# State updates of the HGRN chunks: one matmul bank and one update per step, against four banks and all updates in a row

**Profile.** One profiled execution on the slowest core, in us unless ns is written; L12 is line 12 of the kernel. 1 busy time (PEld: TensorE's weight loads), 2 busy tenths in 40 slices (PEclk: granted clock), 3 DMA queues, 4 the chain that ended last, 5 costly groups with the idle time before them and its releaser, 6 DMA issues.

```text
span 7836.2 us, 78158 instructions; the slowest of 8 cores (7801.7 to 7836.2 us)
## 1 busy us (share of the span) xinstructions
PE 3610.6 (46%) x26098; PEld 2291.5 (29%) x26098; DVE 2227.6 (28%) x4578; ACT 1397.2 (18%) x3240; POOL 256.3 (3%) x371
## 2 busy tenths in 40 slices
PE   0000136646646646565564646464646562343254
PEld 0000024424424424233342323242323231332243
DVE  0000233443343343433323232323232322022013
ACT  0000012222222122222222222222222111111121
POOL 1111000000000000000000000000000000000010
PEclk9999997757757757576675757575757575556556
DMA  6575853314314314141221313030303034844763
GB/s 84 51 85 51 177 159 124 115 61 144 97 58 144 94 61 128 35 137 51 94 100 55 109 36 123 33 124 21 120 28 112 33 100 66 76 83 145 52 113 117
DMA packets 472358, 704.00 MB, mean 90 GB/s; under 512 B 226417, under 2 KB 354641, under 8 KB 469922
## 3 DMA queue, kind: packets, MB, share of 16 engines
q1 hardware_dynamic: 287826, 558.48, 24.4%
q0 software_dynamic: 184144, 140.54, 12.8%
HBM read 791.46 MB, written 80.22 MB: 111 GB/s over the span
## 4 chain that ended last, share of the span: by engine, by line
DMA 31%; PE 28%; DVE 19%; issue 10%; ACT 8%; another core or an unknown queue 3%; DVEq 1%; POOL 1%; ACTq 0%; SPq 0%; POOLq 0%
PE ps L389 26%; DMA wslot<-scr_fi 6%; DMA scr_fi<-w_ffn_in 5%; DMA Vb<-cv 4%; DMA wslot<-scr_fo 3%; DVE Pb L745 3%; ACT Pb L402 3%; DMA KT<-ck 2%; DMA wslot<-w_ada 2%; DVE rden L751 2%; DMA Vb<-ck 2%; DMA scr_fo<-w_ffn_out 2%; PE ps L393 1%; DMA scr_tm<-w_in 1%
## 5 line engine op out<-in xcount | busy, mean ns | idle before, releaser
L389 PE MATMUL ps<-hm,wslot 128*128 128x256 bf16 (+1 forms) x9216 | 1234.7, 297 | 669.9 <-DMA wslot<-scr_fm 162.0
L389 PEld LDWEIGHTS ps<-hm,wslot 128*128 128x128 bf16 x9216 | 934.5, 109 | 970.7 <-issue 811.4
L389 PE MATMUL ps<-Pb,Vb 128*64 128x256 bf16 x864 | 328.7, 380 | 1179.2 <-DVE Pb L745 1179.2
L402 ACT ACTIVATE Pb<-ps 128x256 bf16<-128x256 f32 x864 | 320.7, 371 | 1606.1 <-PE ps L389 1606.0
L389 PE MATMUL ps<-wslot,hm 128*128 128x384 bf16 x1632 | 464.4, 445 | 169.3 <-ACT hm L402 65.1
L745 DVE TENSOR_TENSOR Pb<-Pb,mstrip 128x256 bf16<-128x256 bf16 x864 | 243.1, 281 | 1010.7 <-ACT Pb L402 1010.5
L389 PEld LDWEIGHTS ps<-Pb,Vb 128*64 128x64 bf16 x864 | 110.6, 128 | 1390.1 <-issue 1390.1
L393 PE MATMUL ps<-ident,cin 17*128 17x17 f32 x8 | 1.0, 262 | 844.9 <-POOL epsb L499 844.9
L389 PE MATMUL ps<-actT,wslot 128*128 128x256 bf16 (+1 forms) x3168 | 352.0, 272 | 66.1 <-DMA wslot<-scr_fo 65.2
L1048 DVE TENSOR_TENSOR actT<-ps,et 128x256 bf16<-128x256 f32 (+1 forms) x396 | 162.4, 410 | 753.1 <-PE ps L389 669.3
L389 PE MATMUL ps<-Pb,onesb 128*64 128x256 bf16 x864 | 352.6, 408 | 0.0
(11 more groups left out here) (202 smaller groups left out, 4296.9 us busy)
## 6 DMA issues: line engine op xcount, KB each, us to landing
wslot<-scr_fi SPq DMA_DIRECT2D x396, 512.0 KB, 4.5
wslot<-scr_fo SPq DMA_DIRECT2D x144, 704.0 KB, 5.6
wslot<-scr_tm SPq DMA_DIRECT2D x108, 768.0 KB, 5.2
wslot<-scr_fm SPq DMA_DIRECT2D x72, 768.0 KB, 4.4
wslot<-w_ada SPq DMA_DIRECT2D x96, 512.0 KB, 5.7
wslot<-scr_wo SPq DMA_DIRECT2D x72, 512.0 KB, 3.3
scr_fi<-w_ffn_in POOLq DMA_DIRECT2D x88, 256.0 KB, 4.5
Vb<-cv POOLq DMA_DIRECT2D x32, 576.0 KB, 7.3
```

The source lines that it names most:

```text
L389: P.op("pe", lambda e: e.matmul(out, lhsT, rhs, start=start, stop=stop, skip_group_check=True), reads=reads, writes=[bank])
L402: return e.activation(out, in_, func, scale=scale, **kw)
```

**Starting point.**

| | us |
|---|---|
| time, median of 3 runs | 7830.09 (7827.65 to 7842.78) |
| profiled execution, its own time | 7837.72 |
| its span on the slowest core | 7836.2 |
| PE busy | 3610.6 (46%) |
| PE weight loads busy | 2291.5 (29%) |
| VectorE (DVE) busy | 2227.6 (28%) |
| ScalarE (ACT) busy | 1397.2 (18%) |
| mean granted TensorE clock, all cores | 0.70 to 0.704 of full speed |

**Reference program.**

```python
def step(S, inp):
    qc, lfc, kc, vc = inp
    b = jnp.cumsum(lfc, axis=2)
    ...
    o = jnp.einsum('bhts,bhsv->bhtv', a, vc) + jnp.einsum('bhtk,bhkv->bhtv', qc * jnp.exp(b), S)
    b_last = b[:, :, -1:, :]
    S = jnp.exp(b_last[:, :, 0, :])[..., None] * S + jnp.einsum('bhsk,bhsv->bhkv', kc * jnp.exp(b_last - b), vc)
    return S, o
```

**Change tried.** Each chunk's state addition gets a PSUM bank of its own (4, 5, 6, 3), and all 24 of these matmuls are recorded in one step. The queries' matmuls of chunk 0 form the next step. Then one step holds all twelve VectorE operations of the four updates: the decay is now done in place in `Sst`, and the bf16 states behind chunks 0 to 2 go to `Sb3`, that behind chunk 3 to `Sbf`. The queries' matmuls of chunks 1 to 3 follow in one step each, reading `Sb3`. `Stmp` is gone. The step count `n_hg` goes from 9 to 11 per tile.

```diff
-    Stmp = sb("Stmp", [64, 6, 64])
-    B_Stmp = Buf("Stmp")
+    Sb3 = sb("Sb3", [64, GP - 1, 6, 64], BF16)
+    B_Sb3 = [Buf("Sb3_%d" % g) for g in range(GP - 1)]
...
+            pbanks = [4, 5, 6, 3]
             for g in range(G):
+                bk = pbanks[g]
                 for h in range(6):
-                    mm(ps[0:64, 6, h * 64:(h + 1) * 64], Khz[:, g, h * 64:(h + 1) * 64], Vh[:, j, h * 64:(h + 1) * 64], h == 0, True,
-                       [B_Khz, B_Vh[j]], PB[6])
+                    mm(ps[0:64, bk, h * 64:(h + 1) * 64], Khz[:, g, h * 64:(h + 1) * 64], Vh[:, j, h * 64:(h + 1) * 64], h == 0, True,
+                       [B_Khz, B_Vh[j]], PB[bk])
+            yield
+            for h in range(6):
+                mm(ps[:, 7, h * 64:(h + 1) * 64], Qz[:, (h * G) * 128:(h * G + 1) * 128], Sbf[:, l, h, :], False, False,
+                   [B_Qz, B_Sbf[l]], PB[7])
+            yield
+            for g in range(G):
+                bk = pbanks[g]
+                ebl = sap(eb, g * C + C - 1, [[6 * 128, 64], [128, 6], [0, 64]])
+                pv = ps[0:64, bk, 0:384].rearrange("p (h v) -> p h v", h=6)
+                vop(lambda e, ebl=ebl: e.tensor_mul(Sst[:, l, :, :], Sst[:, l, :, :], ebl), [B_S[l], B_eb], [B_S[l]])
+                if g < G - 1:
+                    vop(lambda e, g=g, pv=pv: e.tensor_add(Sb3[:, g, :, :], Sst[:, l, :, :], pv), [B_S[l], PB[bk]], [B_Sb3[g], PB[bk]])
+                else:
+                    vop(lambda e, pv=pv: e.tensor_add(Sbf[:, l, :, :], Sst[:, l, :, :], pv), [B_S[l], PB[bk]], [B_Sbf[l], PB[bk]])
+                vop(lambda e, pv=pv: e.tensor_add(Sst[:, l, :, :], Sst[:, l, :, :], pv), [B_S[l], PB[bk]], [B_S[l], PB[bk]])
+            yield
+            for g in range(1, G):
                 for h in range(6):
-                    mm(ps[:, 7, h * 64:(h + 1) * 64], Qz[:, (h * G + g) * 128:(h * G + g + 1) * 128], Sbf[:, l, h, :], False, False,
-                       [B_Qz, B_Sbf[l]], PB[7])
-                ebl = sap(eb, g * C + C - 1, [[6 * 128, 64], [128, 6], [0, 64]])
-                vop(lambda e, ebl=ebl: e.tensor_mul(Stmp[:, :, :], Sst[:, l, :, :], ebl), [B_S[l], B_eb], [B_Stmp])
-                vop(lambda e: e.tensor_add(Sbf[:, l, :, :], Stmp[:, :, :], ps[0:64, 6, 0:384].rearrange("p (h v) -> p h v", h=6)),
-                    [B_Stmp, PB[6]], [B_Sbf[l], PB[6]])
-                vop(lambda e: e.tensor_add(Sst[:, l, :, :], Stmp[:, :, :], ps[0:64, 6, 0:384].rearrange("p (h v) -> p h v", h=6)),
-                    [B_Stmp, PB[6]], [B_S[l], PB[6]])
+                    mm(ps[:, 7, h * 64:(h + 1) * 64], Qz[:, (h * G + g) * 128:(h * G + g + 1) * 128], Sb3[:, g - 1, h, :], False, False,
+                       [B_Qz, B_Sb3[g - 1]], PB[7])
                 yield
...
-                n_hg = (nt // 128) * 9
+                n_hg = (nt // 128) * 11
```

**After the run.** New time over old: 1.0169, so slower.

The changed kernel takes 7971.34 us (median of 10 runs, 7934.52 to 8015.64) against 7835.36 us (median of 10, 7816.88 to 7884.45) before. The ratio is 1.0169, 95% interval 1.0138 to 1.0201: slower, by about 132 us at that ratio. The forecast of 7960 us, range 7910 to 8000, holds it.

What follows compares the result with a forecast made beforehand. Attention's serial chain, with no work ahead, was taken as the bound: 5.9 us lost per tile at the row against 1.7 saved, net 4.2 over 32 tiles, 134 us, giving 7960 us, range 7910 to 8000.

Steps and rivals of the forecast that it cites:

- The cut dependence costs almost nothing: State matmuls waiting for the state add: TensorE waited 5.8 us over the whole span, so cutting this gains almost nothing.
- The term: HGRN chunks in attention before the change: 0.43 us lost per chunk, 1.7 us per tile, 54 us in all.
- the way to the other side: VectorE drains the row beside matmuls TensorE was waiting to issue: 54 us saved, 7776 us; chance of faster 0.03.
- The row puts 7.8 us between two mask products: 0.21 + 11 x 0.65 + 0.47: VectorE's queue in attention: twelve dependent state operations put the next mask product 7.8 us behind instead of 1.95.
- 5.9 us lost per tile, 32 tiles, 188 us: Attention's chain at the row: the delayed mask product loses 5.9 us per tile while TensorE waits, over 32 tiles.
- Steps and pairing count nothing: Interleave of HGRN with attention: eleven instead of nine steps cover some blocks worse, others better; counted as nothing.
- Nothing gives it back: TensorE in attention already runs at half clock and moves next to no DMA data, so nothing offsets the loss.

Runs made afterwards that it cites:

- The other pair with equal TensorE order: Changed kernel's banks and early state matmuls, nine steps per tile as before the change: one row of twelve VectorE operations, 7916.78 us, against four rows of three, 7788.19 us.

**Why the prediction was right.**

The main cause: the change records the twelve VectorE operations of a tile's four state updates in one row. VectorE takes its queue in order, so attention's next mask product waits behind them, and TensorE and ScalarE wait for that product. Two mask products stand 7.84 us apart there instead of 1.95. With nine of those twelve operations moved behind the query matmuls of their own chunks, and nothing else changed, the kernel took 7806.89 us in place of 7971.34, and its attention and HGRN stages ("mixing stages", from the first HGRN matmul to the output projection, 16 per core) 2282.7 us in place of 2416.2. The kernel before has 2301.5 us there. The Trainium skill, PSUM — Partial Sum Buffer, section "Engine vs sequencer instructions", calls VectorE's queue a strict FIFO and says that matmuls start in program order. The trace agrees: in block 8 an exponential was done at 6424.00 us and its mask product began at 6429.99, right behind the row.

The steps of the forecast, one by one:

- *The cut dependence costs almost nothing.* As a wait of the state matmuls, right: 5.8 us before over the whole span. But decoupling the state matmuls from the updates is worth more than that wait. It also frees VectorE's adds from waiting for the matmuls of their own step, for which the forecast took 1.7 us per tile, or 54 us, as lost before. With own banks and early state matmuls, and rows of three in the old nine steps per tile, the mixing stages were 61 us shorter than before and the kernel took 7788.19 us, ratio 0.9909 (0.9874 to 0.9943). The term was right within 7 us, and so was the way to the other side that the forecast named (7776 us, if nothing were held back).
- *The row puts 7.8 us between two mask products: 0.21 + 11 x 0.65 + 0.47.* Right: 7.84 us.
- *5.9 us lost per tile, 32 tiles, 188 us.* About right where a row stands in attention, too large as what the row in one piece costs. The two kernels that differ in the row alone, cut into four pieces or not, have the same mask products in the same order, so that they can be compared one by one. Around the row they stand 173 us closer when it is cut, in 30 of the 32 tiles: 5.8 us each. In the two others, in block 2, the row comes after the last mask product of attention, where none waits for it. The forecast left out that the pieces cost something as well: 27 us in 20 places at a head's end, where a reciprocal of 1.75 us already takes VectorE's idle time, and 13 us behind attention's last mask product. What is left is the 134 us (2416.2 less 2282.7) by which the stages grow with the row in one piece, 4.2 us per tile. The other pair with equal TensorE order gives 135 us (2375.3 less 2240.6).
- *Steps and pairing count nothing.* Wrong. With four rows of three in both, the 11 steps per tile give 2282.7 us and the 9 steps 2240.6 us: +42 us. In the kernel with one bank they gave +23 us (7860.4 us, ratio 1.0017, 0.9993 to 1.0041). In that kernel one of the added steps also parted an add from its matmuls, which gave back an estimated 18 us, so the two figures do not contradict each other. The cost is HGRN's last steps, left over when attention is through. From the last mask product to the output projection it is 9, 8 and 8 us in blocks 1, 4 and 7 with 11 steps and four rows of three, against 0.7 us with 9 steps; in block 2 it is 13.8 against 6.2, and in block 3 the reverse, 0.7 against 8.0. Over the 16 stages these tails are 95 us against 48.
- *Nothing gives it back.* Right: outside the mixing stages a core took 5507.9 us before and 5506.1 after (medians of eight), and the granted clock was 0.51 and 0.52 of full speed in the last such stage, nearly all of it at the lower level (1.2 GHz).

The way from the kernel before to the changed one has three measured steps: -61 us (banks and early matmuls), +42 (steps and pairing on top of that) and +134 (the row in one piece), +115 us in all. That they add up is no test, since each is measured from where the last one ended. With steps and pairing first it is +23, -42 and +134, so the share of the first two depends on their order; that of the row was measured with either number of steps. The forecast had -54, 0 and +188, in sum 134. The mechanism and the sign of the two large terms were right; but that the total came out so near is luck. A row term 54 us too large as a net cost and a term of 42 us for steps and pairing, put at nothing, nearly cancelled, and the slowest core's time holds some 21 us that are no part of the sum.

The median time rose by 136 us (7835.36 to 7971.34), 21 us more than the mixing stages. The median core of the profiled run rose by 114 us (7808.4 to 7922.6); the slowest core stood 53 us above that median after and 28 us before. What makes the slowest core stand out was not tried and stays open.

**What to carry to other kernels.**

Where a serial chain (here matmul, exponential, mask, matmul) crosses an engine, what counts is how long a row of foreign work stands between two of its operations there, not the engine's busy share (28% before and after). Work that fits the idle gap is free (three operations end 1.98 us behind a mask product, in a step of 1.95 to 2.27 us), and twelve in one row cost the chain the rest. Where the chain's own work fills the gap, as at a head's end here, even three cost 1.0 to 1.8 us. Decoupling a recurrence by banks is worth having only if its updates are still handed out in pieces of that size; and when the number of steps of an interleave changes, look at what is left over at the end of each block.

**What was not expected of the hardware.**

A VectorE operation that waits for the one before it starts 0.10 us after that one has ended. One that does not wait starts 0.08 us before the end. The same operation shows both in the changed kernel. The decay of the state, `Sst<-Sst,eb`, behind a mask product that it does not need, starts at 6422.36, with the mask product running from 6422.15 to 6422.44. Behind the state operation that it waits for, it starts at 6424.31, with that one running from 6423.66 to 6424.21. The mask product behind the row, which waits for none of it, starts at 6429.99, before the last state operation ends at 6430.07. In the trace of that core as a whole, 1459 operations that wait on VectorE's own semaphore start 0.10 or 0.11 us after the end of the one before, whatever their shape, and 508 without such a wait start 0.07 to 0.09 us before it. So it is the wait that makes the difference of 0.18 us, and not the shape of the operation. The Trainium skill, VectorE: DVE Perf Modes, section "The DRAIN you can't avoid", reports from a series of copies that a semaphore after each costs nothing extra. For the operations of this kernel the trace does not agree: over eleven such starts the 0.18 us are 2.0 us of the 7.84, and the measured 0.65 us from start to start is what a row of this kind is to be costed with.
